# The last two row groups of every gate-up matrix loaded in two pieces of 1 MB, each with its own signal

## The edit

Chunk 3 of a gate-up matrix (row groups 6 and 7) is no longer one load of 2 MB. `load_last_rows` issues it as two loads of 1 MB, one for each row group, directly behind one another under the wait that stood before chunk 3; each adds to a semaphore of its own, `row_landed[parity][0]` and `[1]`. PE waits for row group 6 and for row group 7 apart, where it waited once, ahead of row group 6, for both. A load now gives each of 128 partitions one piece of 8 KB, taken from HBM at a step of 16 KB. The first two matrices, which came row group by row group already, only change the semaphore that their last two row groups count on. What PE, the other engines and the rest of the queue do is the same.

```diff
+        row_landed = [[sem(f"row_landed{u}_{q}") for q in range(2)] for u in range(2)]
...
+            def row_signal(parity, k):
+                return row_landed[parity][k - 6] if k >= 6 else gu_landed[CH * parity + k // 2]
+
             def load_row(e, parity, k):
                 m, r = divmod(k, 2)
                 sp.dma_start(gu_ring[:, KT * parity + k, :],
                              w_gu[0, e, 2 * P * m:2 * P * m + 2 * P, :].rearrange("(p r) n -> p r n", r=2)[:, r, :]
-                             ).then_inc(gu_landed[CH * parity + m], 16)
+                             ).then_inc(row_signal(parity, k), 16)
+
+            def load_last_rows(e, parity):
+                src = w_gu[0, bass.ds(e, 1), 6 * P:8 * P, :].rearrange("a (p r) n -> (a p) r n", r=2)
+                for q in range(2):
+                    sp.dma_start(gu_ring[:, KT * parity + 6 + q, :], src[:, q, :]).then_inc(row_landed[parity][q], 16)
...
             def item_gu(i, e, parity, chunks=range(CH)):
                 for m in chunks:
                     sp.wait_ge(gu_used, 8 * i + (2 * m - 14))
-                    load_gu(e, parity, m)
+                    if m < 3:
+                        load_gu(e, parity, m)
+                    else:
+                        load_last_rows(e, parity)
...
-                    if k % 2 == 0:
+                    if k >= 6:
+                        pe.wait_ge(row_landed[u][k - 6], landed - 16)
+                    elif k % 2 == 0:
```

## The computation

```python
def expert_block(args):                 # xblk: the tokens routed to expert e
    xblk, e = args
    hgu = xblk @ w_gu[e] + b_gu[e]      # w_gu[e]: 1024 x 2048, 8 MB
    gate = jnp.minimum(hgu[:, :D_FF], SWIGLU_LIMIT)
    up = jnp.clip(hgu[:, D_FF:], -SWIGLU_LIMIT, SWIGLU_LIMIT)
    act = gate * jax.nn.sigmoid(SWIGLU_ALPHA * gate) * (up + 1)
    return act @ w_down[e] + b_down[e]  # w_down[e]: 1024 x 1024, 4 MB
```

## The kernel as it stood

| | |
|---|---|
| median of 3 runs | 1094.67 us (1093.05 to 1094.97) |
| the profiled execution, its own time | 1093.51 us |
| its span, first to last instruction | 1091.8 us |
| PE busy | 1052.6 us (96%) |
| VectorE, ScalarE, GpSimd busy | 459.0, 173.2, 8.9 us |
| moved by DMA | 432.68 MB, 396 GB/s over the span |
| gate-up chunks of 2 MB (L420) | 119 issues |
| down halves of 2 MB (L427) | 60 issues |

### One profiled run, no edit

How to read it: one execution, slowest core, us unless ns; L and a number is a source line. 1 busy time by engine, 2 the same in 40 slices (tenths; PEclk the granted TensorE clock), 3 DMA queues, 4 the chain that set the end, 5 groups by cost and what they waited for, 6 DMA issues and landing times.

```text
span 1091.8 us, 17310 instructions
## 1 busy us (share of the span) xinstructions
PE 1052.6 (96%) x7085; PEld 512.4 (47%) x7085; DVE 459.0 (42%) x778; ACT 173.2 (16%) x293; POOL 8.9 (1%) x21
## 2 busy tenths in 40 slices
PE   8999999999999999999999999999999999999995
PEld 7999975433333343344333333333443433343332
DVE  5567665233333333333333333333333333332354
ACT  5445533100000000000000000000000000000012
POOL 1000100000000000000000000000000000000000
PEclk9999999999999999999999999999999999999999
DMA  9873899999999999999999999999999999999993
GB/s 303 272 223 114 312 403 383 429 427 427 428 427 431 427 429 429 426 432 426 429 429 426 432 426 429 429 427 431 427 428 430 426 431 429 427 430 425 427 424 143
DMA packets 52480, 432.68 MB, mean 396 GB/s; under 512 B 4629, under 2 KB 21545, under 8 KB 26203
## 3 DMA queue, kind: packets, MB, share of 16 engines
q1 hardware_dynamic: 50817, 430.52, 95.0%
q10 hardware_dynamic: 1634, 1.74, 0.6%
HBM read 431.10 MB, written 1.39 MB: 396 GB/s over the span
## 4 chain that ended last, share of the span: by engine, by line
PE 64%; DMA 27%; DVE 4%; issue 4%; ACT 1%; SPq 1%; DVEq 0%; ACTq 0%
PE PS L1144 23%; PE PS L1173 17%; DMA down_ring<-in_w_down_dram 16%; DMA gu_ring<-in_w_gu_dram 11%; PE PS L912 9%; PE PS L1076 3%; PE PS L1120 2%; PE PS L943 2%; PE PS L1122 1%; PE PS L1187 1%; PE PS L1157 1%; PE PS L1155 1%; DVE pick_twice L1585 1%; PE PS L1191 1%; PE PS L863 0%
## 5 line engine op out<-in xcount | busy, mean ns | idle before, releaser
L1144 PE MATMUL PS<-gu_ring,XgT 128*64 128x512 f32 x2048 | 469.3, 599 | 3.8 <-DMA gu_ring<-in_w_gu_dram 3.6
L1144 PEld LDWEIGHTS PS<-gu_ring,XgT 128*64 128x64 f32 x2048 | 135.1, 136 | 267.1 <-issue 246.3
L1173 PE MATMUL PS<-down_ring,actT 128*64 128x512 f32 x984 | 219.5, 596 | 8.8 <-DMA down_ring<-in_w_down_dram 8.8
L1616 DVE TENSOR_TENSOR Y<-PS,Y 128x1024 f32<-128x1024 f32 (+1 forms) x96 | 117.0, 1220 | 255.2 <-PE PS L1122 255.2
L1173 PEld LDWEIGHTS PS<-down_ring,actT 128*64 128x64 f32 x984 | 67.4, 137 | 136.2 <-issue 119.0
L1647 DVE SCALAR_TENSOR_TENSOR y_low<-PS,slot_gate,y_high 128x512 fp32r<-128x512 f32 x31 | 23.3, 751 | 230.4 <-ACT y_high L799 230.4
L811 ACT ACTIVATE work<-PS 128x512 f32<-128x512 f32 x32 | 19.1, 597 | 456.3 <-PE PS L1144 456.3
L912 PE MATMUL PS<-h_high,win_high 128*128 128x264 f32 (+2 forms) x256 | 71.3, 287 | 0.0
L912 PE MATMUL PS<-h_high,win_low 128*128 128x264 f32 (+2 forms) x256 | 71.0, 286 | 0.0
L912 PE MATMUL PS<-h_low,win_high 128*128 128x264 f32 (+2 forms) x256 | 70.9, 286 | 0.0
L799 ACT ACTIVATE y_high<-PS,slot_gate 128x512 fp32r<-128x512 f32 x31 | 21.3, 687 | 257.1 <-PE PS L1173 257.1
(11 more groups left out here) (236 smaller groups left out, 780.4 us busy)
## 6 DMA issues: line engine op xcount, KB each, us to landing
gu_ring<-in_w_gu_dram SPq DMA_DIRECT2D x119, 2048.0 KB, 28.5
down_ring<-in_w_down_dram SPq DMA_DIRECT2D x60, 2048.0 KB, 21.4
gu_ring<-in_w_gu_dram SPq DMA_DIRECT2D x18, 1024.0 KB, 9.9
gu_ring<-in_w_in_dram SPq DMA_DIRECT2D x16, 1024.0 KB, 8.7
gu_ring<-in_w_down_dram SPq DMA_DIRECT2D x4, 1024.0 KB, 27.6
down_ring<-in_w_down_dram SPq DMA_DIRECT2D x3, 1024.0 KB, 9.4
down_ring<-in_w_pool_up_dram SPq DMA_DIRECT2D x1, 2048.0 KB, 11.8
gu_ring<-in_w_conv_out_dram SPq DMA_DIRECT2D x2, 1024.0 KB, 6.2
```

The source lines that it names most:

```text
L1144: last = mm(PS[SLOTS * h:SLOTS * h + SLOTS, b, :], XgT[:, k, :], w[:, D * b + HALF * h:D * b + HALF * h + HALF], start=(k == 0), stop=(k = ...
L1173: last = mm(PS[SLOTS * h:SLOTS * h + SLOTS, bank, :], acts[:, f % 4, f // 4, :], rows[:, f, HALF * h:HALF * h + HALF], start=(f == 0), sto ...
L1616: tt(Y[rows, t, :].rearrange("p (h n) -> p h n", h=2), PS[rows, bank:bank + 2, :], Y[rows, t, :].rearrange("p (h n) -> p h n", h=2), ALU.a ...
```

## A guess before measuring

The never-idle load stream plus PE's tail was taken as the bound. 29 split chunks at 0.065 us (+1.9) less 0.6 at row group 6 gave +1.3 on the 1094.67 median: 1096.0 us, range 1093.9 to 1098.1.

## Timing with the edit

The edit hardly moved the run time (+0.13%).

The changed kernel takes 1094.82 us (median of 22 runs, 1093.57 to 1096.92), the kernel before, on the same chip, 1093.45 us (22 runs, 1091.64 to 1095.35). The ratio is 1.0013 with a 95% interval of 1.0007 to 1.0019: **+1.4 us, between 0.8 and 2.1**. Forecast were +1.3 us and a difference of less than 0.2%. The forecast in absolute terms, 1096.0 us, stood on a median of only three runs, 1094.67; with 22 runs the base is 1.2 us lower, and so is the result.

A forecast was written before the change was run, and what follows sets the result against it.

The forecast's parts named there:

- What bounds the kernel: Whole kernel: the time is the end of a load stream that never runs dry, plus PE's tail behind it.
- What the change removes: Item 31, row group 6: the wait for both row groups goes, gaining 0.60 us once; bounds nothing to 0.65.
- The slack of 0.63 at item 30's second down half: Item 30's second down half lands at 1062.72, PE wants it at 1063.35; the 0.60 us gain just uses this up.
- What the change adds: Thirty 2 MB loads become sixty of 1 MB: 0.065 us a pair, 29 pairs +1.9 us; bounds 0.02 and 0.117.
- 424 GB/s of the stretches: Reading (b), 165 to 177 us, 1 MB loads alone at 422, 424, 427 GB/s: 0.058 us a pair, between 0.02 and 0.08.
- The second way of the prediction, by the down half: Item 30's down half: 30 split chunks ahead, 30 x 0.065 = +1.95, less its slack of 0.63: +1.3 us again.
- What costs nothing: SP's extra DMA issue (0.33 us an item) and PE's added wait and register instruction at row group 7 cost nothing.
- Split loads at 0.117 us: Rival: split pairs cost more, as in the 419 GB/s stretch: +2.8 us, 1097.5 us; chance 0.26, alone or with instruction loads.
- Loads served together: Rival: both loads of a pair land together, no gain at row group 6: +2.0, 1096.7 us; inside the forecast's 0.69.
- A larger gain: Rival: all ten gate-up waits, 3.6 us, go; with luck -1.3, 1093.4 us; chance of faster 0.04.
- Instruction loads either way: Rival: instruction packets on other DMA engines move the end up to 1.2 us: 1094.8 or 1097.2 us; ending within 0.69.
- A fixed time for each load: Rival: each 1 MB load pays 2.9 us over its bytes, 30 times: +87 us, 1182 us; chance 0.01.

The follow-up runs named there:

- the second pair: Kernel before and changed kernel, both unchanged, each profiled once more: 1093.49 us and 1095.44 us.
- twin with one wait: Changed kernel, chunk 3 still in two 1 MB loads, but PE waits for both ahead of row group 6: 1095.96 against 1092.88 us for the kernel before.
- paired rows: Against the changed kernel, row groups 4 and 6 in one 2 MB load, 5 and 7 in another, 8 KB pieces: 1100.41 against the kernel before's 1093.14 us.
- all rows apart: Against the changed kernel, all four gate-up chunks as two 1 MB loads, a wait at each row group: 1102.5 us against 1092.88 for the kernel before.
- before again: The kernel before, unchanged, profiled a second time: 1093.49 us, span 1091.7.
- after again: The changed kernel, unchanged, profiled a second time: 1095.44 us, span 1093.6.

## Review

### Why the prediction was right

*What bounds the kernel* held in the four traces: the share stays at 1.01, PE waits more rather than less in the items between, and in the second pair the 29 splits arrive at row group 4 of item 31 in full, 2.34 us. The prediction did not see how narrowly this holds: in the last items PE alone takes 29.49 us, as long as the stream within 0.13 us, and by the estimate above PE waits in item 31 mainly because of the late landing at 1034 to 1041 us. How much of the price the end would feel without that landing is not shown; it may be a reason why the timed difference lies below that of the traces.

*What the change removes*: forecast was a gain of 0.60 us, once, at row group 6 of item 31. The second pair of traces shows 0.65, and no new wait at row groups 6 or 7. The slack of 0.63 at item 30's second down half was, as said, used up, and a little more: 0.20 us of waiting appear there, and 0.45 of the gain are left.

*What the change adds* is the term that was mis-sized. The forecast took 0.065 us for a pair, from the four 1 MB loads at the end; measured are 0.083 in the item pace of the change, 0.085 in its second trace and 0.073 in its twin with one wait. Pairs land 4.97 us apart, not 4.95. The reason for the choice, that the cost would be felt in landings, was sound, but four loads read to 0.01 us are a short ruler; 424 GB/s of the stretches in the earlier trace rows would have given 0.058, 422 the right 0.08. With 0.083 the sum is 29 x 0.083 - 0.45 = +2.0 by the traces; the timed +1.4 (0.8 to 2.1) holds both this and the forecast. The second way of the prediction, by the down half, gives the same with the measured price: 30 x 0.083 - 0.63 = +1.9. That +1.3, from too small a price and too large a gain, lies nearer to the timed +1.4 than this better sum does is luck.

*What costs nothing* held: the additional issue on SP and the wait on PE appear nowhere: PE has no wait at row group 7, the price is there with both waits at one place, and with paired rows it is there without a wait more.

*The rivals.* Split loads at 0.117 us fell. Loads served together fell: the first of a pair lands 2.48 us behind the load ahead of it, the second 2.49 us behind the first. A larger gain fell: the waits at the other chunks grew. Instruction loads either way are a spread between executions, not a difference of the kernels (last section). A fixed time for each load fell most clearly: all rows apart adds 119 loads and costs 9.3 us, 0.08 each. By the rule of the Trainium skill, page "SBUF — State Buffer", section "The DMA setup-cost knee" (about 2 us for every DMA), taken as time of the stream, 119 loads would be an estimate of +238 us: in a queue that is never empty the traces do not agree with it. The pairing of rows shows that it isn't loads that are paid for.

### What to carry to other kernels

Where a queue of loads never runs dry, each additional piece makes the end of the stream later, and the kernel pays for it as long as its compute engine still waits for the stream there; a wait removed in the middle is only moved to the next load. So split a load only where its end is waited for behind the last of the stream, here the final 12 MB, and give the rest the largest pieces that still let a load start as soon as its place is free. Read the price of a piece from the pace of whole items in a paced stage, not from a few landings.

### What the runs showed of the hardware

The price of a piece hardly depends on its size: from 32 KB down to 4 KB each additional piece costs 8 to 10 ns beside its bytes. Landings of 2 MB in the stages above, worked out from the last semaphore count of each load:

```
32 KB pieces, 4 MB loads: 9.71 us, 4.86 for 2 MB
16 KB pieces, 2 MB loads: 4.89 to 4.90
 8 KB pieces, 1 MB loads: 2.48 + 2.49 = 4.97
 8 KB pieces, 2 MB loads: 4.96 to 4.98
 4 KB pieces, 1 MB loads: 2.55 + 2.56 = 5.11
```

With pieces of 8 KB 2 MB land in the same time as one load or as two. Apart from this pace some landings come later by a jump, in us, at about 197, 997 and 1034 to 1041 us:

```
before          0.15  0.33  1.11
before again    0.69  0.00  1.56
after           1.55  0.00  1.54
after again     0.73  0.00  1.56
```

They differ between two executions of one kernel as much as between the kernels, at the first two places above all; at the last three of four are 1.54 to 1.56. They can explain a part of the spread of the runs (3.7 us for before, 3.4 for after). Each of the four executions has one packet of instructions between 1030 and 1040 us; in the first of before (queue, packets, MB, share of 16 engines):

```profile
q8 instruction: 1, 0.02, 0.7%
```

0.7% of 16 engines in 10 us is 1.1 us of one engine, and a load counts as landed only with the last of its 16 signals (30 more loads brought 480 more packets under 512 B). That the packet makes the jump is argued from time and size; no run here took it away. Against it: 1.54 to 1.56 us are more than the packet's 1.1, and the changed kernel's second execution has such a packet between 990 and 1000 us as well, without a jump there.
